# Writing the rotation's sine products back into their PSUM bank: a two-layer encoder trunk on eight cores

## The chip, the cores and the metric

The kernel runs on the 8 cores of one Trainium2 chip. Each core computes one 128-row tile of the output by itself, from a window of 1024 rows that ends with its own tile; the cores exchange nothing. The metric is the device time of one execution in microseconds (us), which is the time of the slowest core. Five engines of a core matter here: TensorE (PE in the profile, with its weight loads as PEld), VectorE (DVE), ScalarE (ACT), GpSimd (POOL), and SyncE (SP), which issues the transfers. SBUF is the memory that all of them but the PE's outputs use; PSUM holds the PE's outputs in eight banks of 512 fp32 columns by 128 partitions.

## The reference, cut to what matters

Two layers, each with a norm, one wide input projection, two attention branches (A with a relative-position bias, B with rotary positions, grouped heads and a sink), a gated merge and an output projection. The change touches only how the rotary positions are applied to branch B's queries and keys:

```
def rope(t, pos):
    half = t.shape[-1] // 2
    ang = pos[..., None] * inv_freq
    cos, sin = jnp.cos(ang)[:, :, None, :], jnp.sin(ang)[:, :, None, :]
    t1, t2 = tf[..., :half], tf[..., half:]
    return jnp.concatenate([t1 * cos - t2 * sin, t2 * cos + t1 * sin], axis=-1)
...
qbr = rope(qb.reshape(b, s, B_Q_HEADS, HEAD_DIM), positions)
kbr = rope(kb.reshape(b, s, B_KV_HEADS, HEAD_DIM), positions)
```

## The kernel before

fp32 products are made from a high and a low part of each operand (`w_hi`, `w_lo`, `hTb`): three matmuls (`mm3`, L893 to L895) for each 128 rows of the contraction. GpSimd and ScalarE split the weights into these parts as they arrive; GpSimd's subtraction is L794 and reads two SBUF tiles.

The attention of a layer is a list of units (a head or pair of heads with one tile of queries). Each engine walks the same list in steps (`steps(l)`). In step s TensorE makes the scores of unit s (`qk`, L980 and L993), then a stretch of the input projection that fills the time (`FILL`, cut into "pieces", each with one PSUM bank of three, `bank(n)`), then the transposes of the probabilities of unit s-2 (`tr`, L1005), then the product with the values of unit s-3 (`av`, L1018 and L1025). VectorE in the same step adds up the outputs of unit s-4 (L1646), takes the row maxima of unit s (L1609, L1617), rotates a piece that was finished in the step before (`rope`, L1565 to L1586), makes the low parts of what was transposed (`evac_lo`, L1552), and then the low part of the transposed probabilities of unit s-2 (`p_lo`, L1637). ScalarE makes the exponentials (L1318, L1323) and the high parts (L1335 copies the transposed probabilities out of PSUM). GpSimd adds bias and padding for the next unit (`with_pad`, L826, which reads two SBUF tiles), scales the probabilities (L842, L846) and splits weights (L788, L794).

Twelve pieces hold branch B's keys (`KV`) and queries (`QB`) and are rotated: nine in layer 0, three in layer 1. `rope(n)` runs on VectorE. For a piece in PSUM it writes the products with the cosines to an SBUF tile `rc` and the products with the sines to an SBUF tile `rs` (both L1575), then, in place in `rc`, a difference (L1585) and a sum (L1586), each of half the columns, one operand from `rc` and one from `rs`. `rotated(n)` (L553) gives the two tiles. After that, `turn(n)` on TensorE (L956) transposes the rotated rows from `rc` back into the piece's own bank, from which ScalarE and VectorE take the high and low parts (L1269 to L1275, L1548 to L1552). In layer 0 the turn is the last work of TensorE's step, behind `av`; in layer 1 it stands in front of `tr`. A piece's bank is used again by the third piece behind it, once its low part is out (`bank_free`).

Of the kernel before, what the change touches and what calls it, by code (L numbers as in the profile page):

```python
# [7 lines left out]
F32 = mybir.dt.float32  # L8
# [3 lines left out]
ALU = mybir.AluOpType  # L12

CORES = 8
P = 128
# [11 lines left out]
HALF = HD // 2  # L27
# [213 lines left out]
def rank(kinds):  # L241
    no, out = 0, {}
    for x in PIECES:
        if x.kind in kinds:
            no += 1
            out[x.n] = no
    return out
# [3 lines left out]
STAGE_NO, ROPE_NO = rank(STAGED), rank(("KV", "QB"))  # L251
# [92 lines left out]
def build(nc, x, positions, norm_g, weights, rel_bias, sinks, final_g, rope_freq, pad, out):  # L344
    ctx = ExitStack()
    with ctx:
        base = (nc.sbuf_base + 1023) // 1024 * 1024 - 512

        def at(name, shape, dt, kb):
            return nc.alloc_sbuf_tensor_at(name, shape, dt, offset=base + int(kb * 1024))  # L350
# [4 lines left out]
        def wait(eng, s, value):  # L355
            if value > 0:
                eng.wait_ge(s, value)
# [36 lines left out]
        bm = [[at(f"bm{l}{i}", [P, SW], F32, kb) for i, kb in enumerate(at_)] for l, at_ in enumerate(((193, 153.5), (193, 92)))]  # L394
        bias = [at(f"bias{i}", [P, SW], F32, 188 + 2.5 * i) for i in range(BIAS_BUFS)]
        rc = [[at(f"rc0{i}", [P, 512], F32, 80 + 4 * i) for i in range(2)], [at("rc1", [P, 256], F32, 100)]]
        rs = [[at(f"rs0{i}", [P, 512], F32, 82 + 4 * i) for i in range(2)], [at("rs1", [P, 256], F32, 186.5)]]
        ya = at("ya", [P, HP, NB], F32, 178)
        yb = at("yb", [P, HP, NB], F32, 88)
        z_act = [at(f"z_act{i}", [P, NB], F32, 170 + 2.5 * i) for i in range(2)]  # L400
# [14 lines left out]
        cos_t = at("cos_t", [P, ST, HALF], F32, 203)  # L415
        sin_t = at("sin_t", [P, ST, HALF], F32, 204)
        h7 = at("h7", [P, KC, P], F32, 88)
        ident = at("ident", [P, P], F32, 205)
# [119 lines left out]
        def bank(n):  # L538
            return acc[:, 5 + n % 3, :]

        def turned(n):

            return bank(n).rearrange("p (b s) -> p b s", b=2)
# [9 lines left out]
        def rotated(n):  # L553

            l = PIECES[n].l
            return [v[l][(ROPE_NO[n] if l == 0 else 0) % len(v[l])] for v in (rc, rs)]

        def rows_of(u):
            return slice(u * HD, u * HD + HD)
# [331 lines left out]
        def _(pe):  # L891
# [57 lines left out]
            def turn(n):  # L949

                x = PIECES[n]
                pe.wait_ge(rope_o, STAGE_NO[n])
                wide = P if x.kind == "KV" else 2 * P
                for cb in range(wide // P):
                    for j in range(len(x.tiles)):
                        mm = pe.transpose(turned(n)[:, cb, j * P:j * P + P],  # L956
                                          rotated(n)[0][:, j * wide + cb * P:j * wide + cb * P + P], ident[:, :])
                mm.then_inc(rt_ps, 1)

            def qk(t):  # L960
# [68 lines left out]
            def steps(l):  # L1029
                units = OF_LAYER[l]  # L1030
                for s in range(STEP0[l], STEPS[l]):
                    if 0 <= s < len(units):
                        qk(units[s])
                    for i, (n, first, end) in enumerate(FILL[l].get(s, [(None, 0, 0)])):
                        if n is not None:
                            piece(n, first, end)
                        if i == 0 and l == 1:
                            for m in staged_at(l, s - 1):
                                turn(m)
                    if 0 <= s - LAG_T < len(units):  # L1040
                        tr(units[s - LAG_T])
                    if l == 0 and s == END[0] - 1 + LAG_V:
                        pe.wait_ge(mx_done, END[0])
                        gate_half(0, 0, 0)
                    if 0 <= s - LAG_V < len(units):
                        av(units[s - LAG_V])
                    if l == 0:
                        for n in staged_at(l, s - 1):
                            turn(n)
# [101 lines left out]
            for i, n in enumerate(V_FIRST[1]):  # L1151
                if i in (1, 2):
                    h_transposes(1, 2 + i)
                if i < 3:
                    piece(n, 0, KC)
                else:
                    piece(n, 0, KC // 2)
                    turn(QA[i - 3])
                    piece(n, KC // 2, KC)
                if i in (2, 3):  # L1160
                    piece(QA[i - 2], 0, KC)
# [27 lines left out]
            for c, br in BRANCH_ORDER:  # L1189
                n = LATE1 + 2 * c  # L1190
# [248 lines left out]
        def _(dve):  # L1439
# [125 lines left out]
            def rope(n):  # L1565
                x = PIECES[n]
                nt, wide, t0 = len(x.tiles), 4 if x.kind == "KV" else 8, x.tiles[0]
                ps = bank(n).rearrange("p (m g c) -> p m g c", m=2, c=HALF)[:, 0:nt, 0:wide, :]
                dve.wait_ge(pj_done, n + 1)
                wait(dve, rt_ps, STAGE_NO[n] - len(rc[x.l]))  # L1570
                if x.kind == "KV":
                    dve.wait_ge(vb_hi, KV_NO[n])
                both = [v[:, 0:nt * wide * HALF] for v in rotated(n)]
                for dst, tb in zip(both, (cos_t, sin_t)):
                    dve.tensor_tensor(dst.rearrange("p (m g c) -> p m g c", m=nt, c=HALF), ps,  # L1575
                                      tb[:, t0:t0 + nt, :].unsqueeze(2).to_broadcast([P, nt, wide, HALF]),
                                      ALU.mult).then_inc(rope_m, 1)
                if x.kind == "KV":
                    v = vb_st[x.l][:, t0 - KBT[x.l][0]:t0 - KBT[x.l][0] + 2]
                    src = bank(n).rearrange("p (m i c) -> p m i c", m=2, c=HD)[:, :, 2:4, :]  # L1580
                    for i in (0, 2):
                        dve.tensor_tensor(v[:, :, :, i, :], src, v[:, :, :, 1, :].bitcast(F32), ALU.subtract)
                dve.wait_ge(rope_m, 2 * ROPE_NO[n])
                c4, s4 = [v.rearrange("p (g t c) -> p g t c", t=2, c=HALF) for v in both]
                dve.tensor_tensor(c4[:, :, 0, :], c4[:, :, 0, :], s4[:, :, 1, :], ALU.subtract)  # L1585
                dve.tensor_tensor(c4[:, :, 1, :], c4[:, :, 1, :], s4[:, :, 0, :], ALU.add).then_inc(rope_o, 1)  # L1586

            def staged(n):
                x = PIECES[n]
                if x.kind in ("KV", "QB"):  # L1590
                    rope(n)
                elif x.kind == "QA":
                    dve.wait_ge(pj_done, n + 1)
                    dve.wait_ge(rt_ps, STAGE_NO[n] - 1)
                    dve.tensor_copy(rc[1][0][:, :], bank(n)[:, 0:256]).then_inc(rope_o, 1)
                else:
                    dve.wait_ge(z2_tanh, Z2_NO[n])
                    dve.scalar_tensor_tensor(out=rc[1][0][:, :], in0=rc[1][0][:, :], scalar=1.0, in1=bank(n)[:, 0:256],
                                             op0=ALU.add, op1=ALU.mult).then_inc(rope_o, 1)
# [134 lines left out]
            for i in range(KC):  # L1734
                m = merged[i % 2][:, :]
# [53 lines left out]
            t = QT[1][0]  # L1789
# [46 lines left out]
```

## Time and profile before

| what | value |
|---|---|
| median of 3 runs | 761.18 us (759.9 to 761.61) |
| the profiled execution | 760.92 us, of which the slowest core's span is 759.1 us |
| spans of the eight cores | 749.5 to 759.1 us |
| busy share of the span | PE 97%, PEld 92%, DVE 51%, ACT 37%, POOL 47% |
| the chain that ended last | PE 79%, DVE 10%, issue 3%, ACT 3%, DMA 2% |
| of that chain, L1585 (the first of the two sums) | 1% |

The profile is that of core 7, the slowest. The span runs from its first to its last instruction; the 1.8 us between it and the execution's time lie around it. The busy share of an engine counts the time in which it executes instructions. The chain that ended last is followed back from the last instruction: at each step to what released it. The stretch from 200 to 280 us holds layer 0's rotations, and 654 to 671 us holds those of layer 1.

### The profile page before, as it was taken

The numbers are of one execution on the slowest core, as the hardware profiler recorded it, in microseconds if no ns is written. First come the engines' busy times: TensorE is split into PE (matmuls) and PEld (weight loads), VectorE is DVE, ScalarE is ACT, GpSimd is POOL, SyncE is SP. The second block draws the span as 40 slices with busy tenths as digits, with TensorE's granted clock in tenths as the row PEclk, the third lists the DMA queues.
The fourth block names the chain that finished last, engine by engine and source line by source line (L and its number), as shares of the span: only waits on it lengthen the run. The fifth ranks groups of instructions, "written<-read, shape, count | busy, mean of one in ns | idle before, by whom it ended". The sixth has DMA issues, their size and how long they took to land.

```text
span 759.1 us, 12425 instructions; the slowest of 8 cores (749.5 to 759.1 us)
## 1 busy us (share of the span) xinstructions
PE 736.7 (97%) x4794; PEld 699.1 (92%) x4794; DVE 385.7 (51%) x935; ACT 283.6 (37%) x679; POOL 355.3 (47%) x311
## 2 busy tenths in 40 slices
PE   8899999999999999999999999999999999999996
PEld 6798999999998999999999999998888899988885
DVE  5874776676888886677311111112156325563322
ACT  5525675665554545454110101111312324343202
POOL 2315876655867357868454451750881025231000
PEclk9999999999999999999999999999999998999999
DMA  8324315312121122222222210415424044586760
GB/s 252 112 82 129 122 47 127 103 28 74 46 77 49 40 113 68 64 65 57 77 63 83 85 57 28 139 56 167 165 112 145 1 137 165 188 291 224 258 210 29
DMA packets 26076, 82.32 MB, mean 108 GB/s; under 512 B 3969, under 2 KB 4737, under 8 KB 26018
## 3 DMA queue, kind: packets, MB, share of 16 engines
q1 hardware_dynamic: 26018, 81.52, 33.6%
q8 instruction: 39, 0.64, 0.3%
q14 instruction: 19, 0.16, 0.1%
HBM read 79.76 MB, written 5.82 MB: 113 GB/s over the span
## 4 chain that ended last, share of the span: by engine, by line
PE 79%; DVE 10%; issue 3%; ACT 3%; DMA 2%; SPq 1%; POOL 0%; DVEq 0%; ACTq 0%; POOLq 0%
PE acc L893 20%; PE acc L895 19%; PE acc L894 19%; PE acc L938 6%; DMA xt<-x 2%; PE acc L1005 2%; PE acc L1018 2%; PE acc L1197 2%; PE acc L1186 2%; DVE pt L1637 1%; PE acc L980 1%; PE acc L981 1%; DVE rc L1585 1%; PE acc L993 1%; DVE xt L1506 1%
## 5 line engine op out<-in xcount | busy, mean ns | idle before, releaser
L893 PE MATMUL acc<-hTb,w_hi 128*128 128x320 f32 x576 | 180.3, 313 | 1.0 <-DVE k L1534 1.0
L895 PE MATMUL acc<-hTb,w_lo 128*128 128x320 f32 x576 | 179.4, 311 | 0.0
L894 PE MATMUL acc<-hTb,w_hi 128*128 128x320 f32 x576 | 179.3, 311 | 0.0
L794 POOL TENSOR_TENSOR w_lo<-w_raw,w_hi 128x1024 fp32r<-128x1024 f32 x60 | 149.0, 2483 | 15.8 <-ACT w_hi L1229 11.4
L788 POOL TENSOR_SCALAR w_hi<-w_raw 128x1024 fp32r<-128x1024 f32 x52 | 56.9, 1094 | 149.2 <-DMA w_raw<-weights 132.7
L893 PEld LDWEIGHTS acc<-hTb,w_hi 128*128 128x128 f32 x576 | 109.9, 191 | 1.3 <-issue 1.3
L894 PEld LDWEIGHTS acc<-hTb,w_hi 128*128 128x128 f32 x576 | 109.8, 191 | 0.0
L895 PEld LDWEIGHTS acc<-hTb,w_lo 128*128 128x128 f32 x576 | 109.7, 191 | 0.0
L893 PE MATMUL acc<-w_hi,hTb 128*128 128x256 f32 (+1 forms) x248 | 76.0, 306 | 0.6 <-DVE qb L1552 0.3
L842 POOL TENSOR_SCALAR s<-s,small 128x640 f32<-128x640 f32 (+1 forms) x48 | 37.7, 785 | 82.8 <-DVE small L1625 82.6
L826 POOL TENSOR_TENSOR bm<-bias,pad_f 128x640 f32<-128x640 f32 (+1 forms) x48 | 74.2, 1546 | 0.9
L895 PE MATMUL acc<-w_hi,hTb 128*128 128x256 f32 (+1 forms) x248 | 74.5, 300 | 0.0
L894 PE MATMUL acc<-w_lo,hTb 128*128 128x256 f32 (+1 forms) x248 | 74.4, 300 | 0.0
L1318 ACT ACTIVATE s<-s,small 128x640 f32<-128x640 f32 (+1 forms) x48 | 39.1, 814 | 62.3 <-DVE small L1609 62.0
L1741 DVE SCALAR_TENSOR_TENSOR merged<-gate,acc 128x640 f32<-128x640 f32 x8 | 6.6, 822 | 103.0 <-PE acc L895 103.0
L1637 DVE TENSOR_TENSOR pt<-acc,pt 128x384 fp32r<-128x384 f32 (+2 forms) x88 | 41.0, 503 | 33.7 <-ACT pt L1335 33.6
L893 PEld LDWEIGHTS acc<-w_hi,hTb 128*128 128x128 f32 x248 | 47.2, 191 | 2.8 <-issue 1.4
L1335 ACT ACTIVATE pt<-acc 128x384 fp32r<-128x384 f32 (+2 forms) x88 | 35.5, 451 | 36.0 <-PE acc L1005 35.7
L895 PEld LDWEIGHTS acc<-w_hi,hTb 128*128 128x128 f32 x248 | 47.3, 191 | 1.6
L894 PEld LDWEIGHTS acc<-w_lo,hTb 128*128 128x128 f32 x248 | 47.3, 191 | 1.4
L1404 ACT ACTIVATE gate<-acc 128x640 f32<-128x640 f32 x16 | 11.3, 705 | 80.3 <-PE acc L895 80.3
L938 PE MATMUL acc<-w_raw,h 128*128 128x256 f32 x176 | 41.1, 388 | 0.0
(218 smaller groups left out, 1570.8 us busy)
## 6 DMA issues: line engine op xcount, KB each, us to landing
w_raw<-weights SPq DMA_DIRECT2D x94, 512.0 KB, 4.4
wy_raw<-weights SPq DMA_DIRECT2D x12, 512.0 KB, 6.8
bias<-bias_dram SPq DMA_DIRECT2D x16, 320.0 KB, 3.9
xt<-x SPq DMA_DIRECT2D x8, 512.0 KB, 11.9
wo_raw<-weights SPq DMA_DIRECT2D x6, 512.0 KB, 8.2
bias_dram<-ext_dram SPq DMA_DIRECT2D x1, 2560.0 KB
xr<-x SPq DMA_DIRECT2D x5, 512.0 KB, 10.3
wx_raw<-weights SPq DMA_DIRECT2D x4, 512.0 KB, 9.7
```

The lines of the kernel that those rows point to most:

```text
L788: pool.tensor_scalar(hi, raw, 1.0, 1.0, ALU.mult, ALU.mult).then_inc(hi_pool, 1)
L794: pool.tensor_tensor(lo, raw, hi.bitcast(F32), ALU.subtract).then_inc(lo_pool, 1)
L826: pool.tensor_tensor(bm_of(t)[:, 0:w], bias[head(t) % BIAS_BUFS][:, SW - w:SW], pad_f[:, k0:k0 + w], ALU.add).then_inc(bm_done, 1)
L842: pool.tensor_scalar(s, s, rinv[:, i, 0:1], 1.0, ALU.mult, ALU.mult).then_inc(pr_done, 1)
L893: pe.matmul(dst, stat[0], mov[0], start=first, stop=False)
L894: pe.matmul(dst, stat[0], mov[1], start=False, stop=False)
L895: return pe.matmul(dst, stat[1], mov[0], start=False, stop=last)
L938: mm = pe.matmul(bank(n)[:, 0:256], h7[:, k, :], whole_pair(x.blocks[0], k), start=k == 0, stop=k == KC - 1)
L1005: mm = pe.transpose(tr_bank(g)[:, j * P:j * P + P], s_of(t)[:, a:a + P], ident[:, :])
L1318: act.activation(s, s, ACT.Exp, bias=nmax[:, i, 0:1], scale=-1.0, accum_out=esum[:, i, 0:1]).then_inc(ex_done, 1)
L1335: act.activation(dst, src, copy).then_inc(ph_done, 1)
L1637: dve.tensor_tensor(lo, src, hi.bitcast(F32), ALU.subtract).then_inc(pl_done, 1)
```

## The change

The tile `rs` goes away. The products with the sines are written in place, over the projection's own values in the piece's PSUM bank (`ps`), after the products with the cosines have read them. Each of the two sums then takes one operand from the SBUF tile `rc` and one from the bank. Number, order and size of the instructions on each engine stay as they are, and so do all waits.

```
-        rs = [[at(f"rs0{i}", [P, 512], F32, 82 + 4 * i) for i in range(2)], [at("rs1", [P, 256], F32, 186.5)]]
...
         def rotated(n):
             l = PIECES[n].l
-            return [v[l][(ROPE_NO[n] if l == 0 else 0) % len(v[l])] for v in (rc, rs)]
+            return rc[l][(ROPE_NO[n] if l == 0 else 0) % len(rc[l])]
...
-                both = [v[:, 0:nt * wide * HALF] for v in rotated(n)]
-                for dst, tb in zip(both, (cos_t, sin_t)):
-                    dve.tensor_tensor(dst.rearrange("p (m g c) -> p m g c", m=nt, c=HALF), ps,
+                turned_by = rotated(n)[:, 0:nt * wide * HALF].rearrange("p (m g c) -> p m g c", m=nt, c=HALF)
+                for dst, tb in zip((turned_by, ps), (cos_t, sin_t)):
+                    dve.tensor_tensor(dst, ps,
                                       tb[:, t0:t0 + nt, :].unsqueeze(2).to_broadcast([P, nt, wide, HALF]),
                                       ALU.mult).then_inc(rope_m, 1)
...
                 dve.wait_ge(rope_m, 2 * ROPE_NO[n])
-                c4, s4 = [v.rearrange("p (g t c) -> p g t c", t=2, c=HALF) for v in both]
-                dve.tensor_tensor(c4[:, :, 0, :], c4[:, :, 0, :], s4[:, :, 1, :], ALU.subtract)
-                dve.tensor_tensor(c4[:, :, 1, :], c4[:, :, 1, :], s4[:, :, 0, :], ALU.add).then_inc(rope_o, 1)
+                c5, s5 = [v.rearrange("p m (g t) c -> p m g t c", t=2) for v in (turned_by, ps)]
+                dve.tensor_tensor(c5[:, :, :, 0, :], c5[:, :, :, 0, :], s5[:, :, :, 1, :], ALU.subtract)
+                dve.tensor_tensor(c5[:, :, :, 1, :], c5[:, :, :, 1, :], s5[:, :, :, 0, :], ALU.add).then_inc(rope_o, 1)
```

## Rows read from the trace of the kernel before

**Rows 1.** Busy time by stretch: us, PE, PEld, DVE, ACT, POOL, PEclk, DMA share, GB/s
```profile
200.00:280.00 80.00, 75.19 (x612) 73.72 (x612) 69.08 (x183) 41.47 (x112) 48.85 (x50) 1.00 0.21 66
```

**Rows 2.** Waits of PE: line, awaited engine and line, total us, times, longest
```profile
PE acc L956 <- DVE rc L1586: 4.7, 7, 1.6
```

**Rows 3.** Timeline of PE: start, us, engine, line, operation, in brackets the idle before
```profile
208.53 0.44 PE L956 MATMUL acc<-ident,rc 128*128 128x128 f32 x2 [0.32 <-DVE rc L1586]
219.03 0.44 PE L956 MATMUL acc<-ident,rc 128*128 128x128 f32 x2 [0.25 <-DVE rc L1586]
239.64 0.66 PE L956 MATMUL acc<-ident,rc 128*128 128x128 f32 x4 [0.27 <-DVE rc L1586]
246.10 0.65 PE L956 MATMUL acc<-ident,rc 128*128 128x128 f32 x4 [1.31 <-DVE rc L1586]
247.62 0.35 PE L893 MATMUL acc<-w_hi,hTb 128*128 128x256 f32 x1 [0.28 <-DVE qb L1552]
264.19 0.66 PE L956 MATMUL acc<-ident,rc 128*128 128x128 f32 x4 [0.79 <-DVE rc L1586]
273.62 0.66 PE L956 MATMUL acc<-ident,rc 128*128 128x128 f32 x4 [1.60 <-DVE rc L1586]
670.90 0.44 PE L956 MATMUL acc<-ident,rc 128*128 128x128 f32 x2 [0.20 <-DVE rc L1586]
```

**Rows 4.** Timeline of DVE, the two sums of the rotation
```profile
206.61 1.67 DVE L1585 TENSOR_TENSOR rc<-rc,rs 128x128 f32<-128x128 f32 x1
217.41 1.37 DVE L1585 TENSOR_TENSOR rc<-rc,rs 128x128 f32<-128x128 f32 x1
237.61 1.64 DVE L1585 TENSOR_TENSOR rc<-rc,rs 128x256 f32<-128x256 f32 x1
243.09 1.27 DVE L1585 TENSOR_TENSOR rc<-rc,rs 128x256 f32<-128x256 f32 x1
244.28 1.76 DVE L1586 TENSOR_TENSOR rc<-rc,rs 128x256 f32<-128x256 f32 x1
...
263.38 0.42 DVE L1585 TENSOR_TENSOR rc<-rc,rs 128x256 f32<-128x256 f32 x1
271.52 1.71 DVE L1585 TENSOR_TENSOR rc<-rc,rs 128x256 f32<-128x256 f32 x1
```

**Rows 5.** Timeline of POOL, the same stretch
```profile
241.67 2.41 POOL L794 TENSOR_TENSOR w_lo<-w_raw,w_hi 128x1024 fp32r<-128x1024 f32 x1
244.03 1.73 POOL L826 TENSOR_TENSOR bm<-bias,pad_f 128x640 f32<-128x640 f32 x1
```

**Rows 6.** Groups of DVE instructions by line and form: count, busy us, mean ns, idle
```profile
L1646 DVE TENSOR_TENSOR ya<-acc,ya 64x128 f32<-64x128 f32 x80 | 22.9, 286 | 2.0
L1575 DVE TENSOR_TENSOR rs<-acc,sin_t 128x256 f32<-128x256 f32 x8 | 3.3, 412 | 0.0
L1582 DVE TENSOR_TENSOR vb<-acc,vb 128x256 fp32r<-128x256 f32 x8 | 3.0, 412 | 0.0
L1575 DVE TENSOR_TENSOR rs<-acc,sin_t 128x512 f32<-128x512 f32 x4 | 2.7, 678 | 0.0
L1586 DVE TENSOR_TENSOR rc<-rc,rs 128x128 f32<-128x128 f32 x8 | 2.2, 281 | 0.0
```

**Rows 7.** Timelines of PE, ACT and DVE around 259 us, one row of each
```profile
258.36 0.71 PE L1005 MATMUL acc<-ident,s 128*128 128x128 f32 x5
...
259.43 0.74 ACT L1335 ACTIVATE pt<-acc 128x384 fp32r<-128x384 f32 x2
...
259.93 0.89 DVE L1637 TENSOR_TENSOR pt<-acc,pt 128x384 fp32r<-128x384 f32 x2 [0.21 <-ACT pt L1335]
```

**Rows 8.** Timeline of PEld in layer 1, behind the last rotation's transposes
```profile
671.42 0.53 PEld L1005 LDWEIGHTS acc<-ident,s 128*128 128x128 f32 x5 [0.33 <-POOL s L842]
```

**Rows 9.** The dies: median span of their cores and mean granted TensorE clock
```profile
die 0 (median of its cores): 751.7 us, clock 0.992
die 1 (median of its cores): 757.0 us, clock 0.981
```

More of the change, by code:

```diff
@@ L956, in turn @@
                         mm = pe.transpose(turned(n)[:, cb, j * P:j * P + P],
-                                          rotated(n)[0][:, j * wide + cb * P:j * wide + cb * P + P], ident[:, :])
+                                          rotated(n)[:, j * wide + cb * P:j * wide + cb * P + P], ident[:, :])
                 mm.then_inc(rt_ps, 1)
```

## The prediction

> **What bounds the kernel now.** I read the busy time by stretch first. TensorE is busy nearly everywhere, so only time in which it waits can be won. From 200 to 280 us, where layer 0's nine rotations lie, it is busy for 75.2 of 80 us, VectorE for 69.1 and GpSimd for 48.9 [rows 1]. Next the waits of TensorE: the longest in total is the one at L956, the transposes of a rotated piece, for the second sum (L1586): 4.7 us in seven waits, the longest 1.6 [rows 2]. The timeline of TensorE says where they are: 0.32, 0.25, 0.27, 1.31, 0.79 and 1.60 us in layer 0, 0.20 in layer 1; at 247.62 there is one more, of 0.28 us, for a bank whose low part VectorE was late to take [rows 3]. The other five of the twelve rotations make nobody wait.
>
> Then the question why the sums are late. A sum of 128 columns can take 0.28 us (mean of the eight at L1586) [rows 6] and one of 256 columns 0.42 us, as at 263.38 [rows 4]; but six in layer 0 take 1.27 to 1.76 us [rows 4]. GpSimd's timeline explains it. The sum that began at 243.09 ended at 244.36, which is 0.28 us after GpSimd's subtraction ended (241.67 + 2.41 = 244.08). The next sum began at 244.28 and ended at 246.04, again 0.28 us after GpSimd's next instruction (244.03 + 1.73 = 245.76) [rows 4, 5]. GpSimd reads two SBUF tiles in both. So a VectorE instruction with both operands in SBUF stands still until such a GpSimd instruction is over. Instructions with one operand in PSUM are not held: L1582 keeps to a mean of 0.412 us over eight, and L1646, in place, to 0.286 us over eighty [rows 6], though GpSimd is busy for 61% of the stretch [rows 1].
>
> **What the change does to each part.** No instruction is added, taken away or moved on any engine, no transfer or queue is touched, and the waits are the same. Three forms change, twelve products and twenty-four sums.
>
> *The sums.* Their second operand comes from PSUM, the form of L1646 and L1582. By those rows a sum of 128 columns takes 0.286 us where an unheld one took 0.281, and 256 columns take 0.412 where an unheld one took 0.42 [rows 4, 6]. So I price the change of form at nothing, and the six holds of layer 0 as gone: 1.67 - 0.28 = 1.39 us at 206.61, 1.09 at 217.41, 1.22 at 237.61, 0.85 and 1.34 at 243.09 and 244.28, and 1.29 at 271.52, together 7.2 us of VectorE.
>
> *The sine products.* No row of the trace shows VectorE writing PSUM. The nearest rows are the same products into SBUF, 0.412 us for 256 columns and 0.678 for 512 [rows 6]. Below, I see no reason for a gain over a few hundredths. Above, if reading and writing the same bank had to take turns, the time of the columns would double: 512 against 256 columns cost 0.678 - 0.412 = 0.27 us, so a product would take 0.27 or 0.53 us more. I take no change, because moving an operand between the memories left the durations alone in the rows above; the upper end stays for the range.
>
> *What of it reaches TensorE.* At 208.53 and 219.03 the hold was longer than the wait, so 0.32 + 0.25 = 0.57 us go. From 237 to 264 us the holds take 1.22 + 0.85 + 1.34 = 3.41 us from VectorE. The waits at 239.64, 246.10 and 247.62 go in full: 0.27 + 1.31 + 0.28 = 1.86 us [rows 3]. The sums before the turn at 264.19 were not held; TensorE waited 0.79 us there since VectorE was still behind. VectorE can't use all of its 3.41 us, though. At 259.93 it takes a low part behind ScalarE's copy, which began at 259.43, while TensorE's transposes for it began at 258.36, and the first three of the five are done by about 258.36 + 0.6 x 0.71 = 258.8 [rows 7]. ScalarE could start about 0.5 us sooner, and TensorE is 1.86 sooner, so VectorE can be 2.4 us early, no more. Its sums then end 2.4 us early and TensorE arrives 1.86 early: of 0.79 us, about 0.54 go. That makes 2.4 us for this stretch. At 273.62 the hold of 1.29 us goes and 0.31 us of the wait stay, since all that leads up to it there hangs on TensorE's own transposes. In layer 1 the 0.20 us at 670.90 are worth nothing: the next work of TensorE then waits for GpSimd's probabilities anyway (0.33 us at 671.42) [rows 8], and that wait takes the gain over; what is late there is a bias transfer.
>
> The sum: 0.57 + 2.4 + 1.29 = 4.3 us. Behind 280 us TensorE has next to no idle time and the loads are issued as it frees their places, so I expect the whole of layer 0's gain at the end. The profiled execution took 760.92 us, which would become 756.6; it is 0.3 below the median of the three runs, 761.18, from which the forecast is **756.9 us**. Bounds: all eight waits of layer 0 and the bank gone is 4.7 + 0.3 = 5.0 us, 756.2. With nothing won at 264.19 or 247.62 it is 0.57 + 1.58 + 1.29 = 3.4 us, 757.7. With products that take turns it is 0.57 us, then 3.41 - 3 x 0.53 - 0.27 = 1.55 for the stretch to 264, then 1.29 - 0.53 = 0.76: 2.9 us, 758.3.
>
> A rule against the change: the rows show 0.286 us for 128 columns with a PSUM operand and 0.281 without [rows 6]. The Trainium skill ("VectorE: DVE Perf Modes", section "The TRN2 errata") tables 120 cycles of fixed cost for PSUM sources and 58 for SBUF at 0.96 GHz, from which I estimate 0.065 us more for each sum. The trace disagrees as far as these rows go.
>
> **The rivals.**
>
> *Sums that are longer by their PSUM operand.* Only the two turns at which a wait is left, 264.19 and 273.62, would pay, two sums each. By the rows the price is 2 x 2 x 0.005 = 0.02 us, which changes nothing; if it were ten times as much per sum, the result would be 757.1. Two different forms with equal durations speak against it. By the Trainium skill's table, quoted above from "VectorE: DVE Perf Modes", it would be 4 x 0.065 = 0.26 us, so 757.2, an estimate. 5%.
>
> *The gain comes back later.* Once everything in layer 0 sits elsewhere in time, other VectorE instructions with two SBUF operands may meet GpSimd where they missed it before; each such hold is worth 0.8 to 1.4 us, as those above [rows 4]. Or TensorE, busier by 4 us, gets less clock: the cores of die 1 were granted 0.981 of the full clock (the level of 2.4 GHz) and 757.0 us, those of die 0 0.992 and 751.7 [rows 9], so half of that difference costs 2.7 us. Two holds, or such a loss, leave 758.6 to 759.6; both leave 761 to 762. For it: the slowest core sets the time, and it is on the die with less clock. Against it: GpSimd and VectorE both follow TensorE's steps, so their relative positions mostly stay. 18%.
>
> *The sums are still held*, because the hold goes by the SBUF tile that they write or by the one that they still read. Then nothing moves: 761.2. L1582 and L1646 read and write one SBUF tile each and are not held [rows 6], so 3%.
>
> *Slower: writing the bank that is being read is expensive.* The place is 236 to 264 us, where four sine products stand in one row of VectorE work that TensorE waits for. If each costs z more, VectorE is 3.41 - 4z early there; the turns at 208.53 and 219.03, where the holds were 1.07 and 0.84 us longer than the waits, pay what z exceeds these; and the one at 273.62 gains only 1.29 - z. At z = 1.0 this is 0.4 - 0.6 + 0.3 = 0.1 us, the point from which the kernel gets slower; at z = 1.3 it is 0.1 - 0.2 - 1.8 = -1.9 us, 763.1. It needs products of 1.4 to 1.7 us, three times what they take, and in-place sums at L1646 show nothing like it on the SBUF side [rows 6]. 4%.
>
> **How the numbers follow.** The forecast has 70%, the rivals 5, 18, 3 and 4%. The forecast's own range is 756.2 to 758.3. The three runs before lie up to 1.3 us from their median, so I go 0.8 below the lower bound, to 755.4, and up to 759.6, which takes in the half of the second rival that leaves a gain; this leaves out some 17%. A measurement of this kernel can tell about 0.2%, or 1.5 us, from no change. Faster by more is below 759.7: 70 + 5 + 8 = 83%. Within: 9 of the second rival, the third, and 1 of the fourth, 13%. Slower: 1 + 3 = 4%.
>
> **What would show it.** Right: no sum above 0.45 us in any rotation, also where a GpSimd instruction with two SBUF operands runs; sine products of 0.41 and 0.68 us; waits at the turns of 0.2 to 0.3 us near 260 and 0.3 near 270, and no others in layer 0, under 0.8 us in all; TensorE idle for about 4 us less between 200 and 280; the same busy time of GpSimd. Wrong: sums that still end with a GpSimd instruction; sine products of 0.7 us and more; waits of the same total with another awaited line; a stretch behind 280 us that has grown, with a lower granted clock or a held VectorE instruction in front of it.

## The result

Ten runs of each kernel, in turns on one chip, gave 755.66 us (median) for the changed kernel and 761.5 us for the one before; the ratio is 0.9919, with an interval of 0.9908 to 0.993. Of 761.18 us that is 6.2 us less (5.3 to 7.0), where 4.3 us less were forecast; it makes 755.0 us, just outside the forecast's range of 755.4 to 759.6. The profiled execution took 756.11 us, against 760.92. In some executions, whatever the kernel, the cores of one die or of both are granted a clock of 0.85 to 0.975 and need some per cent longer; the ratios leave these out, and where a trace has such cores only the starts of the matmuls on its others are read.

The lines of the changed kernel's profile stand one lower than those of before: the turn (the transposes of a rotated piece) is L955, the products are L1574, the sums L1584 and L1585. First the changed kernel, core 7: busy time from 200 to 280 us (columns as in [rows 1]), and the waits of PE.

```profile
200.00:280.00 80.00, 79.02 (x647) 78.60 (x647) 64.86 (x195) 44.07 (x124) 49.05 (x56) 1.00 0.23 72
```

```profile
PE acc L955 <- DVE rc L1585: 1.0, 2, 0.7
PE acc L1024 <- DVE yb L1645: 0.8, 1, 0.8
```

TensorE is idle for 1.0 us of the stretch, where it was for 4.8 [rows 1]. The wait for the second sum has fallen from 4.7 us in seven waits [rows 2] to 1.0 us in two. GpSimd's 49.05 us are as before, and VectorE's 64.86 are 4.2 fewer, though the window now holds a little more of the program. The two waits in the timeline of PE of the same core, the turns of 264.19 and 273.62 in [rows 3]:

```profile
258.83 0.66 PE L955 MATMUL acc<-ident,rc 128*128 128x128 f32 x4 [0.67 <-DVE rc L1585]
...
266.98 0.66 PE L955 MATMUL acc<-ident,rc 128*128 128x128 f32 x4 [0.32 <-DVE rc L1585]
```

The groups of DVE by line and form, same core, and the two sums that had been held hardest, with GpSimd's work at that time:

```profile
L1574 DVE TENSOR_TENSOR acc<-acc,sin_t 128x256 f32<-128x256 f32 x8 | 3.4, 420 | 0.0
L1574 DVE TENSOR_TENSOR acc<-acc,sin_t 128x512 f32<-128x512 f32 x4 | 2.7, 686 | 0.0
L1584 DVE TENSOR_TENSOR rc<-rc,acc 128x128 f32<-128x128 f32 x8 | 2.3, 282 | 0.1
L1584 DVE TENSOR_TENSOR rc<-rc,acc 128x256 f32<-128x256 f32 x4 | 1.7, 421 | 0.1
```

```profile
239.95 0.42 DVE L1584 TENSOR_TENSOR rc<-rc,acc 128x256 f32<-128x256 f32 x1
240.29 0.41 DVE L1585 TENSOR_TENSOR rc<-rc,acc 128x256 f32<-128x256 f32 x1
...
238.18 2.41 POOL L793 TENSOR_TENSOR w_lo<-w_raw,w_hi 128x1024 fp32r<-128x1024 f32 x1
240.56 1.56 POOL L825 TENSOR_TENSOR bm<-bias,pad_f 128x640 f32<-128x640 f32 x1
```

The first sum runs wholly, the second for the most part, inside GpSimd's subtraction (238.18 to 240.59), and they take 0.42 and 0.41 us where they took 1.27 and 1.76 [rows 4]. Group means of 282 and 421 ns leave no room for a held first sum, and those of the second (L1585), 279 and 414 ns, none for a second. The sine product, now written to PSUM, takes 0.420 and 0.686 us, 0.008 more than into SBUF [rows 6]. The chain that ended last has VectorE at 7% in place of 10%. The clock is where it was:

```profile
die 0 (median of its cores): 745.5 us, clock 0.992
die 1 (median of its cores): 752.0 us, clock 0.980
```

**Where the time came from.** Both kernels give TensorE the same 4794 matmuls in the same order. So the start of the n-th matmul in one trace can be taken from its start in the other; counted from 199 us on, that is how far TensorE is ahead. In the two stretches with rotations it moves only where a wait has gone, in steps (core 7, us):

| place before | idle shown, PE [rows 3] | idle shown, PEld [below, rows 8] | forecast gain | step measured |
|---|---|---|---|---|
| turn 208.53 | 0.32 | 0.52 | 0.32 | 0.53 |
| turn 219.03 | 0.25 | 0.45 | 0.25 | 0.47 |
| turn 239.64 | 0.27 | 0.47 | 0.27 | 0.46 |
| turn 246.10 | 1.31 | 1.51 | 1.31 | 1.53 |
| bank 247.62 | 0.28 | 0.45 | 0.28 | 0.50 |
| turn 264.19 | 0.79, now 0.67 | 1.00, now 0.87 | 0.54 | 0.12 |
| turn 273.62 | 1.60, now 0.32 | 1.80, now 0.52 | 1.29 | 1.28 |
| layer 1, turn 670.90 and the transposes behind it | 0.20 and none | 0.60 and 0.33 | 0 | 0.42 and 0.31 |

A further 0.07 us come at 251 us. Layer 0 gives 4.96 us on core 7 and 4.93 to 5.00 on all eight. Layer 1 gives 0.04 to 1.06 us by core, 0.76 on core 7, 0.5 on the mean. Ahead of 199 us the cores' shifts go from -1.7 to +2.6 us, with the first transfers; between two traces of the kernel before they did so too. So 5.5 us can be shown by place, inside the interval of the ratio; the other 0.7 us of its middle are not assigned.

The third column is the row that the prediction did not read. In the timeline of PEld of the kernel before, the weight loads of the same turns:

```profile
208.53 0.20 PEld L956 LDWEIGHTS acc<-ident,rc 128*128 128x128 f32 x2 [0.52 <-DVE rc L1586]
...
246.10 0.42 PEld L956 LDWEIGHTS acc<-ident,rc 128*128 128x128 f32 x4 [1.51 <-DVE rc L1586]
...
264.19 0.42 PEld L956 LDWEIGHTS acc<-ident,rc 128*128 128x128 f32 x4 [1.00 <-DVE rc L1586]
...
247.59 0.19 PEld L893 LDWEIGHTS acc<-w_hi,hTb 128*128 128x128 f32 x1 [0.45 <-issue]
...
670.89 0.20 PEld L956 LDWEIGHTS acc<-ident,rc 128*128 128x128 f32 x2 [0.60 <-DVE rc L1586]
```

In layer 0 each idle time is about 0.2 us longer than that shown for PE at the same place, and the steps follow it to 0.05 us. In layer 1 it is 0.40 us longer, and the turn gave 0.42, which is PE's 0.20 and 0.22 more. From here two theories stood against each other. **W**: a wait of TensorE costs its idle time on PE and about 0.2 us more, once for each wait. **I**: it costs the idle time shown on PE, and the rest of the gain comes from elsewhere. Beside that stood the question what exactly holds a sum.

### The profile page after: what moved, and what is told of

It is laid out like the page before. It is cut to its first block, busy times and chain, and to the rows that moved or that the text cites. A ratio compares the mean times of both kernels' runs of the same rounds, so it can differ in the third digit from the quotient of the medians.

```text
span 754.3 us, 12425 instructions; the slowest of 8 cores (744.3 to 754.3 us)
## 1 busy us (share of the span) xinstructions
PE 735.7 (98%) x4794; PEld 699.5 (93%) x4794; DVE 377.8 (50%) x935; ACT 282.7 (37%) x679; POOL 354.8 (47%) x311
## 4 chain that ended last, share of the span: by engine, by line
PE 84%; DVE 7%; ACT 3%; DMA 3%; issue 2%; SPq 1%; DVEq 0%; ACTq 0%
PE acc L892 20%; PE acc L894 20%; PE acc L893 20%; PE acc L937 8%; PE acc L1017 3%; PE acc L1004 3%; DMA xt<-x 3%; PE acc L1196 2%; PE acc L1185 2%; PE acc L979 2%; PE acc L980 2%; PE acc L992 1%; DVE pt L1636 1%; DVE xt L1505 1%; PE acc L1024 1%
```

## The experiments

**1. Both kernels again, in a later set of runs.** No edit. For the changed kernel:

> The changed kernel once more. Theory H (the gain is the removed holds and nothing else): between 200 and 280 us TensorE's stream gains 4.9 to 5.0 us on every core against the profile of before, all of it at the turns of the rotated pieces and at the bank behind one of them, and what lies ahead of 200 us differs between executions by up to 2.6 us either way on single cores without meaning. In layer 1 the gain is 0 to 1.0 us by core. Ratio 0.992 to 0.994. Theory S (part of the 6 us comes from somewhere else, such as the first transfers or the granted clock): the stretch ahead of 200 us or behind 280 us is shorter on all cores by 0.5 us or more, and shows it again here.

Measured: ratio 0.9923 (0.9907 to 0.994). For the kernel before:

> The kernel before once more, as a second trace of it. Theory H: ratio 1.000 within 0.1%; the holds and the waits at the turns are at the same places with the same sizes to 0.1 us in layer 0; the stretch ahead of 200 us differs from the first trace by up to 2 us on single cores, and the waits of layer 1 differ by up to 1 us. Theory S: the stretch ahead of 200 us is the same as in the first trace.

Measured: its waits in layer 0 agree with those of the first trace to 0.06 us on all cores, its start differs by -1 to +1.6 us from core to core, and its layer 1 by up to 1 us; no ratio can be given. Between these two traces too, TensorE gains 4.93 to 5.02 us from 199 to 300 us on the six cores that can be read. So layer 0's gain is the same in both sets of runs and on every core read, and what varies is the start and layer 1.

**2. The change in layer 0 alone.** Layer 1 gets its sine tile back (`sines(n)` is the tile `rs` of the kernel before).

```
-                for dst, tb in zip((turned_by, ps), (cos_t, sin_t)):
+                turned_sin = sines(n)[:, 0:nt * wide * HALF].rearrange("p (m g c) -> p m g c", m=nt, c=HALF) if x.l == 1 else ps
+                for dst, tb in zip((turned_by, turned_sin), (cos_t, sin_t)):
...
-                c5, s5 = [v.rearrange("p m (g t) c -> p m g t c", t=2) for v in (turned_by, ps)]
+                c5, s5 = [v.rearrange("p m (g t) c -> p m g t c", t=2) for v in (turned_by, turned_sin)]
```

> The sine products of layer 1 stay in SBUF, those of layer 0 go to PSUM. Theory H: the stretch from 200 to 280 us is that of the changed kernel; layer 1's last rotation has its held sum back (near 1.0 us in place of 0.28 on cores where GpSimd is in an instruction of L826 at that moment), and the time lies 0 to 1.0 us, about 0.4, above that of the changed kernel: ratio 0.993 to 0.995. The prediction's own pricing (layer 1 worth nothing): the same time as the changed kernel within 0.2 us.

Measured: ratio 0.9932 (0.9918 to 0.9946), and the stream of the changed kernel to 0.07 us on every core up to 650 us. Then it falls behind by 0.52, 0.67, 1.35, -0.03, 0.12, 0.38, 0.58 and 0.08 us on cores 0 to 7. The ratio's interval overlaps that of the changed kernel; it is the stream that tells them apart. The last rotation of core 2, in the timelines of DVE, POOL, PE and PEld of this kernel (its sums are L1591 and L1592, the turn is L961, the transposes behind it L1010):

```profile
657.11 1.62 DVE L1592 TENSOR_TENSOR rc<-rc,rs 128x128 f32<-128x128 f32 x1
...
656.37 0.46 POOL L824 TENSOR_TENSOR bias<-bias,corner 128x128 f32<-128x128 f32 x1 [8.71 <-DMA bias<-bias_dram]
656.91 1.68 POOL L831 TENSOR_TENSOR bm<-bias,pad_f 128x640 f32<-128x640 f32 x1
...
658.79 0.44 PE L961 MATMUL acc<-ident,rc 128*128 128x128 f32 x2 [0.79 <-DVE rc L1592]
...
659.32 0.53 PEld L1010 LDWEIGHTS acc<-ident,s 128*128 128x128 f32 x5 [0.33 <-issue]
```

The sum ends with GpSimd's instruction (658.59) and is 1.34 us too long, as much as this core loses to 0.01 us: 1.01 at the turn, which is PE's 0.79 and 0.22 more, and 0.31 at the transposes behind it. On core 0 the sum takes 0.80 us, 0.52 too many, and the core loses 0.52, with no idle time shown on PE there; on core 3 no sum is held, and nothing is lost. GpSimd starts when a bias transfer lands, so how long the sum is held differs by core. Layer 1 was priced at nothing, and is worth 0.5 us on the mean of the cores.

**3. One piece as before.** Of the twelve pieces only the second of the first query block keeps its sines in SBUF, the one of the turn at 246.10, whose two sums had both been held.

```
-                for dst, tb in zip((turned_by, ps), (cos_t, sin_t)):
+                turned_sin = sines(n)[:, 0:nt * wide * HALF].rearrange("p (m g c) -> p m g c", m=nt, c=HALF) if n == PN[0, "QB", 0, 1] else ps
+                for dst, tb in zip((turned_by, turned_sin), (cos_t, sin_t)):
...
-                c5, s5 = [v.rearrange("p m (g t) c -> p m g t c", t=2) for v in (turned_by, ps)]
+                c5, s5 = [v.rearrange("p m (g t) c -> p m g t c", t=2) for v in (turned_by, turned_sin)]
```

> One of the twelve pieces, the second query piece of layer 0 (the one whose two sums were held for 0.85 and 1.34 us in the kernel before), keeps its sine products in SBUF. Theory W (a wait costs TensorE more than the idle time shown in front of its instruction, since the matmul in front is shown with its pipelined tail): the idle time shown at that turn comes back as about 1.0 to 1.3 us, and TensorE's stream is later behind it by 0.2 us more than that, and by 0.2 us more than the 0.28 where the bank is awaited if that wait comes back. Theory I (the idle time shown is the price): the stream is later by the idle time shown, to within 0.05 us. In both the total is 1.5 to 2.0 us above the changed kernel, ratio about 0.995 to 0.996.

Measured: ratio 0.9947 (0.9931 to 0.9963). Timelines of DVE, POOL, PE and PEld of this kernel, core 7 (sums L1591 and L1592, turn L961, projection L898):

```profile
241.59 0.94 DVE L1591 TENSOR_TENSOR rc<-rc,rs 128x256 f32<-128x256 f32 x1
242.45 1.77 DVE L1592 TENSOR_TENSOR rc<-rc,rs 128x256 f32<-128x256 f32 x1
...
239.83 2.41 POOL L799 TENSOR_TENSOR w_lo<-w_raw,w_hi 128x1024 fp32r<-128x1024 f32 x1
242.19 1.74 POOL L831 TENSOR_TENSOR bm<-bias,pad_f 128x640 f32<-128x640 f32 x1
...
244.27 0.66 PE L961 MATMUL acc<-ident,rc 128*128 128x128 f32 x4 [0.98 <-DVE rc L1592]
245.78 0.35 PE L898 MATMUL acc<-w_hi,hTb 128*128 128x256 f32 x1 [0.27 <-DVE qb L1557]
...
244.27 0.42 PEld L961 LDWEIGHTS acc<-ident,rc 128*128 128x128 f32 x4 [1.18 <-DVE rc L1592]
245.75 0.19 PEld L898 LDWEIGHTS acc<-w_hi,hTb 128*128 128x128 f32 x1 [0.45 <-issue]
```

Both sums end again with GpSimd's instructions (242.24 and 243.93), 0.29 us behind them. PE shows 0.98 and 0.27 us of idle time, PEld 1.18 and 0.45; TensorE loses 1.19 and 0.50 us there on all cores, 0.07 at the next turn, where PE shows no wait, and 0.11 more at the one that stands at 264.19 in the kernel before. That is W, not I.

**4. One more sine product.** The rival on the other side needed dearer products. Here VectorE makes each sine product twice, first into a spare SBUF tile.

```
+                spare = sines(n)[:, 0:nt * wide * HALF].rearrange("p (m g c) -> p m g c", m=nt, c=HALF)
+                dve.tensor_tensor(spare, ps, sin_t[:, t0:t0 + nt, :].unsqueeze(2).to_broadcast([P, nt, wide, HALF]), ALU.mult)
```

> The changed kernel, with one more product of the sines into a spare SBUF tile ahead of the one that is written in place: VectorE does 0.41 us more for each piece of 256 columns and 0.68 us more for each of 512, twelve pieces, 6.0 us in all. This is the slower rival's price, set by hand. Theory W (a wait costs its idle bracket and about 0.2 us more, and VectorE's time costs something only at turns where TensorE still waits for it): nothing at the turns near 208, 219, 239 and 246 us, where VectorE is now ahead by 0.7 us and more; the two waits left near 259 and 267 us grow by 0.68 us each at the most, so TensorE's stream is 0.7 to 1.4 us later than the changed kernel's at 300 us, and the ratio to before 0.9935 to 0.9945. The slower rival's sum (3.41 - 4z in one row of VectorE work, z = 0.68) leaves 0.7 us of the stretch from 237 to 264: then 2 us and more are lost by 300 us, and the ratio is 0.995 or above.

Measured on four cores: 0.82 us lost in two halves near 246, 0.70 near 260, 0.60 near 270, 2.1 in all. So the slower rival's sum came out, and the expectation under W missed 246 us. There the lead of 0.7 us was wrong (why stands below, at the turn of 264.19). It was run once more for its time:

> The kernel with the extra product once more, for its time against the kernel before on undisturbed cores. In the first run's undisturbed cores TensorE's stream lost 2.12 us up to 300 us against the changed kernel (0.82 at 246, 0.70 at 260, 0.60 at 269 us) and 1.0 us more in layer 1. Theory W (a new wait costs 0.2 us more than the idle shown, a wait that only grows costs just its growth): the same three steps to 0.05 us on every core, and a ratio of about 0.992 + 3.1 / 750 = 0.996. If the time goes by the idle shown, 0.36 in place of 0.82 us at 246.

Measured: ratio 0.9968 (0.9956 to 0.998); the same steps on all eight cores to 0.03 us. In layer 1 it loses another 1.1 us on every core. Timelines of PE, the changed kernel first, then this one (turn L961), core 7, then this one's weight loads:

```profile
245.14 0.72 PE L1017 MATMUL acc<-pt,v_late 128*128 128x256 f32 x4
245.70 0.38 PE L955 MATMUL acc<-ident,rc 128*128 128x128 f32 x2
```

```profile
242.55 0.36 PE L898 MATMUL acc<-w_hi,hTb 128*128 128x256 f32 x1 [0.19 <-DVE qb L1557]
...
245.24 0.71 PE L1023 MATMUL acc<-pt,v_late 128*128 128x256 f32 x4
246.15 0.44 PE L961 MATMUL acc<-ident,rc 128*128 128x128 f32 x2 [0.19 <-DVE rc L1593]
...
260.04 0.66 PE L961 MATMUL acc<-ident,rc 128*128 128x128 f32 x4 [1.37 <-DVE rc L1593]
268.78 0.66 PE L961 MATMUL acc<-ident,rc 128*128 128x128 f32 x4 [0.91 <-DVE rc L1593]
...
246.15 0.20 PEld L961 LDWEIGHTS acc<-ident,rc 128*128 128x128 f32 x2 [0.39 <-DVE rc L1593]
```

This shows W in one place. Without a wait the turn begins 0.56 us after the four matmuls ahead of it, 0.16 us before those are shown to end (245.86): a matmul's end overlaps the next one's start. With a wait it begins 0.91 us after them, 0.35 us later, and its own transposes take 0.06 us more. So 0.4 us are lost; the bracket on PE says 0.19, because the overlapped end counts as busy, and the bracket on PEld says 0.39. The two new waits, at 242.55 and 246.15, show 0.38 us together and cost 0.82. The two that only grew, from 0.67 to 1.37 and from 0.32 to 0.91, cost 0.70 and 0.60 us, just what they grew by.

**5. The mirror.** The cosines' products go into the bank, the sines' into SBUF; now the first operand of each sum comes from PSUM, and the sum writes a tile that it doesn't read.

```
-                for dst, tb in zip((turned_by, ps), (cos_t, sin_t)):
+                turned_sin = sines(n)[:, 0:nt * wide * HALF].rearrange("p (m g c) -> p m g c", m=nt, c=HALF)
+                for dst, tb in zip((turned_sin, ps), (sin_t, cos_t)):
...
-                c5, s5 = [v.rearrange("p m (g t) c -> p m g t c", t=2) for v in (turned_by, ps)]
+                c5, s5, o5 = [v.rearrange("p m (g t) c -> p m g t c", t=2) for v in (ps, turned_sin, turned_by)]
+                dve.tensor_tensor(o5[:, :, :, 0, :], c5[:, :, :, 0, :], s5[:, :, :, 1, :], ALU.subtract)
...
```

> The mirror of the change: the products with the cosines are written in place into the PSUM bank, those with the sines stay in SBUF, so that the first operand of each sum is the one in PSUM and the sum is written into a tile that it doesn't read. Theory (what counts is that only one of the two operands is read from SBUF): no sum above 0.45 us in any rotation, products of 0.42 and 0.69 us, TensorE's stream within 0.1 us of the changed kernel's up to 300 us, ratio 0.992 to 0.993. Rival (the hold goes by the tile that the sum writes, or by which operand is in PSUM): sums of 0.8 to 1.8 us at some of the turns, waits of 0.2 us and more behind them, ratio 0.995 to 1.

Measured on four cores: the changed kernel's stream to 0.02 us up to 300 us. Once more, for its time:

> The mirror once more, for its time against the kernel before. If only the one operand in PSUM counts, the ratio is that of the changed kernel, 0.991 to 0.994, and TensorE's stream is the changed kernel's to 0.05 us up to 300 us on every core; if the place of that operand or the tile written counts, 0.995 and more.

Measured: ratio 0.9923 (0.9898 to 0.9947), the stream up to 300 us the same to 0.03 us on all eight cores. Its sums, groups of DVE:

```profile
L1591 DVE TENSOR_TENSOR rc<-acc,rs 128x128 f32<-128x128 f32 x8 | 2.3, 286 | 0.1
L1591 DVE TENSOR_TENSOR rc<-acc,rs 128x256 f32<-128x256 f32 x4 | 1.7, 424 | 0.1
```

No sum is held on any core (the longest takes 0.43 us). Neither the place of the PSUM operand nor the tile written matters; that only one operand is read from SBUF does.

**6. The two waits that are left.** In the steps of these two turns VectorE rotates first and takes the row maxima after. (The split of one weight block on VectorE, ahead of 200 us, moves in front of the maxima with it.)

```
+                    if l == 0 and s in (41, 43):
+                        for n in staged_at(l, s - 1):
+                            staged(n)
...
-                    if l == 0:
+                    if l == 0 and not s in (41, 43):
```

> The changed kernel, with VectorE's rotation put ahead of the row maxima in the two steps whose turns TensorE still waits for (0.7 us near 259 and 0.3 us near 267). Theory W: both waits go and with them 0.2 us each beyond what is shown, so 1.0 to 1.4 us, ratio 0.9905 to 0.991. If a wait is worth only the idle shown, 0.9 to 1.0 us. Rival: the maxima, which come some 1.5 us later, hold up ScalarE's exponentials and the probabilities, TensorE waits for those in place of the turn, and the ratio is 0.992 or above.

Measured on four cores: TensorE 1.0 us later at 300 us. The rival is right. Timelines of PE and PEld of this kernel, core 2 (there the changed kernel has 0.67 and 0.31 us at 259.87 and 268.01), then DVE:

```profile
269.60 0.66 PE L955 MATMUL acc<-ident,rc 128*128 128x128 f32 x4 [1.08 <-DVE rc L1585]
275.88 0.38 PE L892 MATMUL acc<-hTb,w_hi 128*128 128x320 f32 x1 [0.19 <-DVE qb L1551]
...
260.67 0.42 PEld L955 LDWEIGHTS acc<-ident,rc 128*128 128x128 f32 x4 [0.33 <-DVE rc L1585]
274.36 0.20 PEld L955 LDWEIGHTS acc<-ident,rc 128*128 128x128 f32 x2 [0.33 <-DVE rc L1585]
275.85 0.19 PEld L892 LDWEIGHTS acc<-hTb,w_hi 128*128 128x128 f32 x1 [0.42 <-issue]
...
262.11 0.17 DVE L1624 RECIPROCAL small<-small 128x2 f32<-128x2 f32 x1 [0.95 <-ACT s L1322]
```

The first wait goes from PE's view, but TensorE gains 0.54 us there, not 0.87: PEld still shows 0.33 us, which PE doesn't. Then VectorE waits 0.95 us for exponentials that came late because the maxima did, and the second turn waits 0.77 us more than it did. Two new waits behind it, at the turn of 274.36 and the bank of 275.85, cost 0.35 and 0.42 us, again what PEld shows: 0.54 won and 1.54 lost make the 1.0 us.

**7. The gating one step later.** It aims at the wait of 0.8 us at L1024.

```
-GATED_AT = {len(OF_LAYER[0]): (0,), len(OF_LAYER[0]) + 1: (1,), len(OF_LAYER[0]) + 2: (2,), len(OF_LAYER[0]) + 3: (3,)}
+GATED_AT = {len(OF_LAYER[0]) + 1: (0,), len(OF_LAYER[0]) + 2: (1,), len(OF_LAYER[0]) + 3: (2, 3)}
```

> The changed kernel, with the gating of the four blocks of layer 0 one step later. TensorE's wait of 0.8 us for the last rows of yb near 344 us stands behind two gating instructions on VectorE that read two SBUF tiles and last 1.1 to 1.6 us. Theory: without a gating instruction ahead of those rows the wait goes, and 0.8 to 1.0 us are won: ratio 0.991 to 0.992. Rival: the gating instructions then meet the next stage's work, whose first matmuls need the gated rows, and TensorE waits 0.5 us or more there: ratio 0.992 to 0.994.

Measured on four cores: 0.38, 0.47, 0.40 and 0.48 us won near 344 us, half of what was expected. (The 1.05 us on one core, of which the next expectation speaks, are there only up to the next rows of yb, which take 0.57 back.) Once more:

> The gating one step later once more. In the first run TensorE's stream won 0.4 us near 344 us on three of four undisturbed cores and 1.05 us on one, and nothing was given back up to 718 us. If that lasts, the ratio is 0.0005 below the changed kernel's, 0.9915 to 0.992, which an interval of 0.001 can hardly tell from it; the step near 344 us in the traces decides: -0.3 to -0.5 us on most cores. If the gating meets the next stage, the stream is back to the changed kernel's by 660 us.

Measured: ratio 0.9927 (0.9907 to 0.9946), not to be told from the changed kernel's. On core 0 the wait of 0.75 us is gone, which gives 0.99 us, but the next rows of yb now stand behind a gating instruction, and TensorE waits 0.50 us for them, which takes 0.57. The 0.4 us that remain near 344 us stood on seven of the eight cores, but no version here beats the changed kernel by an amount that its time shows.

## Why the prediction was wrong

The direction was right, and so was the mechanism of the holds; the price of TensorE's waits was not, nor was layer 1, and the time of 756.9 us came out too high. By its own steps:

*The sums.* Their price and the end of the holds came out as said, with no sum above 0.42 us on any core, and 0.282 and 0.421 us where 0.286 and 0.412 were taken. What was said of the cause was too narrow. "Such a GpSimd instruction" was one that reads two SBUF tiles; one that reads a single tile holds VectorE too. The changed kernel, core 7, a gating product with two SBUF operands and GpSimd beside it:

```profile
320.66 1.49 DVE L1655 TENSOR_TENSOR yb<-yb,z_act 128x640 f32<-128x640 f32 x1
...
320.43 1.05 POOL L787 TENSOR_SCALAR w_hi<-w_raw 128x1024 fp32r<-128x1024 f32 x1
321.56 2.85 POOL L793 TENSOR_TENSOR w_lo<-w_raw,w_hi 128x1024 fp32r<-128x1024 f32 x1
```

The product ends at 322.15, 0.67 us after the one-operand conversion (321.48); where no GpSimd instruction holds it, it takes 0.81. In the two kernels' traces a held instruction ends 0.15 us behind GpSimd's for 128 columns, 0.28 for 256 and 0.67 to 0.69 for 640, on all cores, 24 times behind this conversion. The subtraction that began while the product still ran took 2.85 us in place of 2.41 [rows 5], so it was held in its turn. The Trainium skill ("SBUF — State Buffer", section "Who interferes with whom") says that a VectorE instruction with two SBUF inputs contends with a GpSimd instruction that reads SBUF, that one with at most one SBUF input, outside its two-port modes, does not, and that the order of issue decides who is blocked. The rows here and experiments 3 and 5 agree.

*The sine products* were priced at nothing and cost 0.008 us each.

*The waits priced by the idle time in front of the matmul.* This is the step that failed. "The waits at 239.64, 246.10 and 247.62 go in full: 0.27 + 1.31 + 0.28 = 1.86 us" gave 0.46 + 1.53 + 0.50 = 2.49, and "0.32 + 0.25 = 0.57 us" at the first two turns gave 1.00. The brackets of five waits that vanished came to 2.43 us, their steps to 3.49: 0.21 us more for each. Experiments 2, 3 and 4 made such waits anew and lost the same surplus; waits that only shrank or grew had none. The Trainium skill ("Perfetto Trace Analysis", section "Tensor Engine Instruction (MATMUL, LD_WEIGHTS)") marks the end that the profiler shows for a TensorE instruction as estimated. The rows of experiment 4 fit that, with the 0.16 us of overlap; why the transposes themselves took 0.06 us more is not shown.

*The turn at 264.19.* "Of 0.79 us, about 0.54 go" was too much: 0.12 went, and 0.67 us stayed where 0.2 to 0.3 were said. Two things were wrong. TensorE came 2.56 us early, not 1.86, by the step above (2.49 and 0.07). And the cap on VectorE's lead, 2.4 us by an estimate at 259.93, was looked for in the wrong place. In the changed kernel's timeline of DVE:

```profile
236.52 0.89 DVE L1636 TENSOR_TENSOR pt<-acc,pt 128x384 fp32r<-128x384 f32 x2 [0.76 <-ACT pt L1334]
```

VectorE now waits 0.76 us for ScalarE's copy right behind the first of the three holds, which were 1.22, 0.85 and 1.34 us. The lead is 0.46 + 0.85 + 1.34 = 2.65 us, and 2.65 - 2.56 = 0.09 us is about what the wait lost. The same 0.76 us are why experiment 4 met no slack at 246 us.

*The turn at 273.62* gave 1.28 us where 1.29 were forecast. The row there fell from 1.60 to 0.32, and a wait that only shrinks carries no surplus.

*Layer 1* was priced at nothing, because "that wait takes the gain over". There was no such wait. In the changed kernel's timelines of PE and POOL, core 7, the same transposes and the same GpSimd instruction:

```profile
664.00 0.71 PE L1004 MATMUL acc<-ident,s 128*128 128x128 f32 x5
...
663.78 0.79 POOL L841 TENSOR_SCALAR s<-s,small 128x640 f32<-128x640 f32 x1
```

The transposes begin while the GpSimd instruction still runs, so they don't wait for it, although the row of 671.42 [rows 8] names it. Each unit has one such instruction and one such group of transposes; counted off in the kernel before, the transposes at 671.45 go with the instruction that ended at 660.35. The 0.33 us came with the held turn: they stand behind it in experiment 2 too, with no awaited engine (659.32), and cost 0.31 us there as here. What makes them isn't shown. So the turn gave 0.42 us and the transposes 0.31 on core 7, and experiment 2 shows that the held sum costs a core up to 1.35 us.

So the sum of 4.3 us missed 1.06 us in the five waits and 0.07 at 251 us, had 0.42 too much at 264.19, and missed 0.5 in layer 1: 4.3 + 1.06 + 0.07 - 0.42 + 0.5 = 5.5 us. The lower bound of 756.2 us had the same fault, since it added the same brackets (its eight waits are six of layer 0, layer 1's 0.20 and the bank).

*The rivals.* Sums longer by their PSUM operand: no, 0.282 and 0.279 us against 0.281. The gain coming back: TensorE's lead from layer 0 stays at 4.7 to 5.7 us on all cores from 300 to 640 us, and the clock of the dies is 0.992 and 0.980, where it was 0.992 and 0.981 [rows 9]. Sums still held: no. The slower one did not happen, but its price was tried in experiment 4. With z = 0.68 us its formula leaves 3.41 - 4 x 0.68 = 0.69 us of the stretch, 1.29 - 0.68 = 0.61 of the last turn and the 0.57 of the first two, so 2.4 of the 4.3 us are lost, or 2.1 with the 0.41 us of the one product of those four that has 256 columns; measured, 2.1 of 4.96 were. With layer 1 the dose (twelve products of 0.41 or 0.68 us) took the ratio from 0.992 to 0.9968, so more than half of the gain. Larger doses were not tried, so the point at which the kernel turns slower was not reached.

## What to carry to other kernels

A tensor_tensor on VectorE whose two operands both lie in SBUF may stand still for as long as GpSimd's instruction beside it lasts; look for sums that end a fixed time for their size after a GpSimd row, and put one operand in PSUM where a bank holds the data anyway. Don't price a wait of TensorE by the bracket in front of the matmul alone: it was 0.2 us short for every wait here that vanished. The idle time of the weight loads at that place was the price to 0.06 us in layer 0, and 0.18 us too much in layer 1. Before a gain is written off to a wait behind it, see whether the awaited instruction is really what that work needs. Follow an engine's won time only as far as its next wait for a third engine: behind the first hold, 0.76 of 1.22 us were lost to ScalarE's copy.

## What the runs showed beside that

A wait of 0.33 us can be missing from the timeline of PE while PEld shows it (experiment 6, at 260.67 and 274.36). And a product of VectorE that reads and writes the same PSUM bank costs the same as one that writes to SBUF, to 0.01 us: 0.420 against 0.412 us for 256 columns, 0.686 against 0.678 for 512.
